# State-space mixer's chunk loop: both directions' products issued before the next tile's sums on TensorE, both directions closed first on VectorE

## The edit

On TensorE both directions' `products` of tile i now stand ahead of both directions' `sums` of tile i+1. On VectorE both `close` of tile i come first, then both `capped` of tile i+1, then both `mix`. ScalarE's program, the buffers and the waits are as they were.

```diff
@@ -1060,9 +1060,10 @@
                 sums(0, d)
             for i in range(NT):
                 for d in range(2):
-                    if i + 1 < NT:
+                    products(i, d)
+                if i + 1 < NT:
+                    for d in range(2):
                         sums(i + 1, d)
-                    products(i, d)
 
         @block.scalar
         def _(act):
@@ -1134,16 +1135,14 @@
             for d in range(2):
                 capped(0, d)
             for i in range(NT):
+                for d in range(2):
+                    close(i, d)
                 if i + 1 < NT:
-                    capped(i + 1, 0)
-                close(i, 0)
-                if i + 1 < NT:
-                    capped(i + 1, 1)
-                    if live(i + 1):
-                        mix(i + 1, 0)
-                close(i, 1)
+                    for d in range(2):
+                        capped(i + 1, d)
                 if live(i + 1):
-                    mix(i + 1, 1)
+                    for d in range(2):
+                        mix(i + 1, d)
```

## The computation

```python
def ssd_core(x, a, bm, cm, s0):
    acum = jnp.cumsum(ac, axis=-1)
    seg = acum[..., :, None] - acum[..., None, :]
    lmat = jnp.exp(jnp.where(incl, seg, -jnp.inf))
    cb = jnp.einsum('bngis,bngjs->bngij', cc, bc)
    m = cb[:, :, :, None] * lmat.reshape(...)
    y_intra = jnp.einsum('bngkij,bngkjp->bngkip', m, xg)
    dte = jnp.exp(acum[..., -1:] - acum).reshape(...)
    cs = jnp.einsum('bngjs,bngkj,bngkjp->bngkps', bc, dte, xg)
    cd = jnp.exp(acum[..., -1])

    def step(s, xs):
        cs_n, cd_n = xs
        return s * cd_n[..., None, None] + cs_n, s
    ...
    y_off = jnp.einsum('bngis,bngkps->bngkip', cc, s_in) * dec_in[..., None]
    y = (y_intra + y_off).reshape(...)
```

## Baseline

| what | before |
| --- | --- |
| time, median of 3 runs | 2696.27 us (2692.99 to 2698.2) |
| profiled execution, its own time | 2702.41 us |
| span of the profile | 2700.5 us |
| TensorE (PE) matmul busy | 2483.4 us, 92% |
| VectorE (DVE) busy | 1513.2 us, 56% |
| ScalarE (ACT) busy | 983.5 us, 36% |
| mean granted TensorE clock | 0.962 |
| the chunk loop in the span | 443.2 us (first sums) to 527.2 us (last close) |

### Profiler output for the unedited kernel

How to read it: one execution, slowest core, us unless ns; L and a number is a source line. 1 busy time by engine, 2 the same in 40 slices (tenths; PEclk the granted TensorE clock), 3 DMA queues, 4 the chain that set the end, 5 groups by cost and what they waited for, 6 DMA issues and landing times. The chain is left out here.

```text
span 2700.5 us, 72223 instructions
## 1 busy us (share of the span) xinstructions
PE 2483.4 (92%) x27163; PEld 1367.8 (51%) x27164; DVE 1513.2 (56%) x2615; ACT 983.5 (36%) x1707; POOL 830.1 (31%) x656
## 2 busy tenths in 40 slices
PE   4999999999799699899879779899999999999976
PEld 2447548745599545799734343233333333333332
DVE  3105464854578603566534566566666666666538
ACT  3513214512222113333211125455555555555422
POOL 1000000000255100111000005566666666666564
PEclk9999998998999899899989889999999999999989
DMA  6001222020000110000123237999989899684177
GB/s 241 28 0 51 92 65 66 33 94 32 2 4 4 38 39 0 3 5 4 55 94 105 113 142 310 340 347 359 359 322 343 332 342 345 254 306 153 71 285 299
DMA packets 109434, 410.20 MB, mean 152 GB/s; under 512 B 20953, under 2 KB 37035, under 8 KB 84140
## 3 DMA queue, kind: packets, MB, share of 16 engines
q1 hardware_dynamic: 76972, 289.81, 29.3%
q0 software_dynamic: 20736, 75.51, 7.2%
q10 hardware_dynamic: 11520, 41.95, 3.9%
HBM read 347.45 MB, written 59.77 MB: 151 GB/s over the span
## 5 line engine op out<-in xcount | busy, mean ns | idle before, releaser
L3323 PE MATMUL bank<-arena 128*32 x1280 | 568.9, 598 | 10.5 <-SPq L68 7.6
L3325 PE MATMUL bank<-arena 128*32 128x512 f32 x3840 | 570.0, 598 | 0.0
L3284 POOL COPY arena<-arena 128x2048 f32 x240 | 448.7, 1903 | 332.1 <-PE bank L3357 326.7
L3323 PEld LDWEIGHTS bank<-arena 128*32 128x32 f32 x1280 | 134.9, 110 | 359.5 <-issue 350.4
L3354 PE MATMUL bank<-arena 128*32 x640 | 289.4, 595 | 5.5 <-POOL arena L3284 5.5
L3357 PE MATMUL bank<-arena 128*32 128x512 f32 x1920 | 290.4, 595 | 0.0
L3478 DVE COPY arena<-arena 128x2048 f32 x80 | 134.8, 1684 | 206.8 <-PE bank L3325 188.4
L3415 ACT COPY arena<-arena 128x2048 f32 x80 | 152.2, 1902 | 169.0 <-PE bank L3325 140.7
L3274 POOL DMA_INDIRECT arena<-normed_rows,arena x80 | 164.2, 2053 | 118.3 <-DVE arena L3462 106.3
L1281 PE MATMUL bank<-arena 64*64 64x64 f32 x4480 | 165.8, 220 | 13.8 <-DVE arena L1353 5.4
L3354 PEld LDWEIGHTS bank<-arena 128*32 128x32 f32 x640 | 70.3, 110 | 197.9 <-issue 197.4
(11 more groups left out here) (554 smaller groups left out, 4457.3 us busy)
## 6 DMA issues: line engine op xcount, KB each, us to landing
arena<-in_exp_w_gate_dram SPq DMA_DIRECT2D x64, 1024.0 KB, 6.3
arena<-in_exp_w_up_dram SPq DMA_DIRECT2D x64, 1024.0 KB, 9.0
arena<-in_exp_w_down_dram SPq DMA_DIRECT2D x64, 1024.0 KB, 9.8
expert_rows<-arena ACTq DMA_DIRECT2D x80, 512.0 KB
arena<-in_w_mod_dram SPq DMA_DIRECT2D x32, 512.0 KB, 4.5
arena<-in_x_dram SPq DMA_DIRECT2D x16, 512.0 KB, 5.7
arena<-in_w_mod_dram SPq DMA_DIRECT2D x8, 1024.0 KB, 18.4
arena<-in_w_in_dram SPq DMA_DIRECT2D x4, 1536.0 KB, 10.2
```

Source lines behind the costliest of these rows:

```text
L3284: last = nc.gpsimd.tensor_copy(down_copy(u), down_of(slots[u]))
L3323: nc.tensor.matmul(out(SUB - 1), XTT[:, b.q, c, rows(SUB - 1)], W[:, :, c], start=first, stop=end)
L3325: last = nc.tensor.matmul(out(u), XTT[:, b.q, c, rows(u)], WC[:, u, :, c], start=first, stop=end)
```

## Expected

The prediction took TensorE to set the pace of the loop's steady part. To 2696 us it added 13 us for idle TensorE in seven steps and 8 us for the clock: 2717 us, range 2706 to 2732.

## On the chip

Slower: a run takes 0.96% more time than it did.

The kernel became slower: 2724.42 us, the median of four runs (2715.52 to 2728.15), against 2696.05 us before (2692.99 to 2698.2). The ratio is 1.0096 with a 95% interval of 1.0076 to 1.0117, or 28 us.

A forecast was written before the change was run, and what follows sets the result against it.

The forecast's parts named there:

- The steady tile was bound by TensorE, with little to spare: In the loop's steady part TensorE sets the pace: a tile takes 8.22 us, products and sums 7.6 us.
- About 2.2 us of idle time a tile, a tile of 10.0 us, 13 us in seven steps: After a tile's last sums TensorE idles about 2.2 us; tile 10.0 us instead of 8.2, 13 us in all.
- The clock may add 11 to 17 us, of which 8 were taken: Products at half clock after idle time in most tiles: 1.6 to 2.5 us a tile, 11 to 17 us.
- 2696 + 13 + 8: Whole kernel: 2696 us before, 13 us for the loop's seven steps, 8 us for the clock, 2717 us.
- Context tiles and tail within a microsecond or two: Outside the seven live-tile steps, the context tiles and the tail change by a microsecond or two.
- It would not be slower if early closing let the products start without waiting for the capping: In the loop: at most 0.6 us a tile x 7 gained, 2692 us; chance 0.02 faster, 0.06 no change.

## Afterwards

### Why the prediction was right

The forecast was 2717 us (2706 to 2732), slower; measured were 2724.4 us against 2696.1, 28 us more by the medians and 22 us more between the two profiled executions. **The main cause is that the new order takes the overlap out of the chunk loop.** TensorE issues both products and then both sums, and after that nothing is ready for it until VectorE has copied and capped the second direction and mixed the first: 2.11 us of idle TensorE in each live tile, which takes 9.94 us instead of 8.22. In the seven steps from one live tile to the next this makes 14.1 us (the last one alone 3.8 us, as it had been shorter before), of which the stretches ahead of them and behind them give 1.5 us back. **The rest is TensorE's clock, which that idle stretch can let fall to half**: 8.6 us in the profiled execution (9.7 us after the change, three falls and a first step that began at half clock, less 1.15 us before it). Together that is the 21.2 us by which the loop, from its first sums to the next phase, became longer. That the idle stretch is what costs the clock was shown by filling it: with seven matmuls of no use in each, all steps ran at full clock at the same 9.94 us, the loop became 9.7 us shorter, and the kernel took 2707.0 us by the median.

Point by point:

- *The steady tile was bound by TensorE, with little to spare.* Right. It was busy for 7.82 us of 8.21 at full clock, so any wait that does not lie under matmuls adds to the tile nearly in full.
- *About 2.2 us of idle time a tile, a tile of 10.0 us, 13 us in seven steps.* Right for the tile: 2.11 us and 9.94 us. The sum came from durations that the trace already had: products 1.79 us and sums 2.01 us a direction, then copy, capping and mixing one after the other. The 13 us took all seven steps as equal; six cost 1.72 us each and the last 3.81 us, 14.1 us.
- *The clock may add 11 to 17 us, of which 8 were taken.* The mechanism was right; that the size came out at 8.6 us is luck. The 11 to 17 us stood for a fall in most tiles, and no row before the change said how many there would be. In the profiled execution three of the seven steps lost 1.6 or 3.2 us to a fall, and the first, where the clock was low already, lost 2 us more than before.
- *2696 + 13 + 8.* The 21 us of the sum are the 21.2 us of the loop in the profiled executions. The median lies 7 us above the forecast for another reason: the medians are 28 us apart, and the 7 us that the loop's profile does not show are not explained.
- *Context tiles and tail within a microsecond or two.* Right: from the first sums to the first live products it took 22.1 us instead of 22.7, and the tail from the last forward products to the next phase shrank from 5.95 to 5.11 us. These 1.5 us make up for most of what the last step cost more than the others, so the order comes to 12.6 us in all, near the 13 of the forecast.
- *It would not be slower if early closing let the products start without waiting for the capping.* It can't: the products also need the mix, and the mix needs the sums, capped by VectorE and put through ScalarE's exponential. (The idle time of the order before was 0.39 us a tile, not the 0.6 us of the forecast.) With the mix moved directly behind its own capping, the forward products waited 0.99 us, but the backward ones then waited 0.64 us, and the tile still took 9.70 us. The kernel took 2712.6 us.

Neither half of the change is the harmless one. With TensorE's order alone changed the kernel took 2740.8 us, as a `close` also fell into the wait (2.92 us a tile). With VectorE's order alone changed it took 2751.9 us, with 5.00 us of idle time a tile. In the old programs the sums of the next tile stand between the two products, and capping, mixing and closing of one direction run under the matmuls of the other; that needs both engines to alternate in the same rhythm.

What stays open: where the other 7 us of the medians come from. From the first matmul of the next phase to the end, over the same code, the six profiled executions (before, after and four variants) took 2170.0 to 2177.6 us, so a scatter of that size lies outside this loop; no row here says in which phase or why. The executions that were only timed show the mean clock of the kernel, not that of the loop, and the kernel after the change scatters more (2715.5 to 2728.2 us) than the one before (2693.0 to 2698.2). A number of falls in the loop that differs from run to run would add to that; it was not seen directly.

### What to carry to other kernels

Where two independent directions share in-order engines, write the issue order of each engine side by side and look for the last ready instruction of the busiest one: the chain on the other engines from there to its next instruction is idle time in every turn. Interleaving the directions hides that chain, and grouping like work with like exposes it; here either engine's order changed alone cost more than both together. When TensorE is the busy engine, an idle stretch of 2 us in every turn can cost more than its length (here the loop became 21.2 us longer with eight stretches of 2.11 us), as the clock may fall after it. Whether that happens is settled by filling the stretch with matmuls that nobody reads; here filling it was cheaper than leaving it (2707 against 2724 us), and not having it was cheaper still (2696 us).

### What the runs showed of the hardware

The same idle stretch does not always have the same consequence. After the change eight stretches of 2.11 us stand ahead of the forward products of the eight live tiles. The first came while the clock was still at half after a wait of 3.20 us at the loop's start; three others, ahead of the products at 477.59, 518.97 and 532.16, were followed by half clock (1.2 GHz); four, ahead of those at 489.16, 499.10, 509.03 and 543.73, were not, at 2.4 GHz before and after. The matmuls ahead of each were the same, and the turns ahead of those at 499.10, 509.03 and 518.97, of which only the last was followed by half clock, were also equal in time (9.93 to 9.94 us at clock 1.00). The Trainium skill, "TensorE: Matmul & The Clock Gate", section "What's actually happening", states that the window in which TensorE's activity is watched runs freely and does not reset when a kernel starts. Equal stretches with unequal results agree with that; no row here shows the phase itself. The same page of the Trainium skill says, in the section "Loop structure matters more than you think", that "Whether your matmuls stay warm is determined by your loop nest": the kernel with seven matmuls of no use in each idle stretch agrees, as its clock stayed at 1.00 in all seven steps, each with an idle stretch of about 0.55 us at its end.

That added work makes a kernel faster was seen here with its price: 1.7 us of matmuls a tile, eight times, took 9.7 us off the loop between the profiled executions and 17 us off the median of the kernel.
